# The two token mixers of a fused layer stack: the first values' slot multiplied first, four query and key units behind it

### Which function is being tuned?

```python
def token_mixer(h, w_in, w_out, lam_params, subln_gain, layer):
    proj = h @ w_in                      # 256 x 1024 by 1024 x 3072: 24 column blocks of 128
    qa, ka, va, qb, kb, vb, qc, kc, vc = jnp.split(proj, idx, axis=-1)
    o_a = dilated_attention(qa * HEAD_DIM ** -0.5, ka, va)          # 6 heads
    o_b = differential_attention(qb1, qb2, kb1, kb2, vb, lam)       # 4 heads, two maps each
    o_c = stick_breaking_attention(qc * HEAD_DIM ** -0.5, kc, vc)   # 6 heads
    mixed = jnp.concatenate([from_heads(o_a), from_heads(o_b), from_heads(o_c)], axis=-1)
    return mixed @ w_out

def second_block(x, ...):
    for layer in range(DEPTH):           # DEPTH = 2
        x = x + 0.5 * rmsnorm(swiglu(rmsnorm(x, g[0]), ...), g[1])
        x = x + rmsnorm(token_mixer(rmsnorm(x, g[2]), ...), g[3])
        x = x + 0.5 * rmsnorm(swiglu(rmsnorm(x, g[4]), ...), g[5])
    return x
```

### What does the change do?

The slot of blocks 6 and 7 (the first values) moves from fourth to first in the order of the slots. Behind it come the units of blocks 2, 3, 0 and 1, then the first scores; the units of blocks 4 and 5 follow one at a time, one ahead of the first transposes and one ahead of the third scores. The lists of ScalarE and VectorE are put in the same order, the wait for the input's chunks moves to the values' product, and VectorE waits for the row of the norm behind the values' eviction.

```diff
-MIX_SLOTS = [((2, 3), "qk", (2, 3)), ((0, 1), "qk", (0, 1)), ((4, 5), "qk", (4, 5)), ((6, 7), "v", (0, 1)), ...
+MIX_SLOTS = [((6, 7), "v", (0, 1)), ((2, 3), "qk", (2, 3)), ((0, 1), "qk", (0, 1)), ((4, 5), "qk", (4, 5)), ...
 # ScalarE
-                projected(0, 4)
+                projected(0, 6)
                 numerators(0)
-                projected(4, 6)
+                projected(6, 7)
                 transposed(0)
                 numerators(1)
-                projected(6, 8)
+                projected(7, 8)
                 numerators(2)
 # VectorE
                 inverse(i)
+                low(u0 + 4)
+                evicted(1)
+                low(u0 + 5)
                 dve.wait_ge(*at("norm_row", i))
-                evicted(0)
-                evicted(1)
-                low(u0 + 4)
-                low(u0 + 5)
                 evicted(2)
                 low(u0 + 6)
+                low(u0 + 7)
                 evicted(3)
-                low(u0 + 7)
+                low(u0 + 8)
+                evicted(4)
+                low(u0 + 9)
+                evicted(5)
                 if n == 0:
                     dve.wait_ge(M.sem("alibi_loaded"), 16)
                     lambdas()
                 dve.wait_ge(*at("lambda_part", "ready", n))
                 pair(0)
-                low(u0 + 8)
-                low(u0 + 9)
-                evicted(4)
-                evicted(5)
                 low(u0 + 10)
+                evicted(6)
+                low(u0 + 11)
                 pair(1)
-                low(u0 + 11)
                 evicted(7)
                 low(u0 + 12)
                 pair(2)
 # TensorE
-                        feature_major(B[PB2[kind, b]][:, 0:T], U, i if unit == 0 else None).then_inc(s_used, 1)
+                        feature_major(B[PB2[kind, b]][:, 0:T], U).then_inc(s_used, 1)
...
                             for k in range(KD):
+                                if unit == 0:
+                                    input_part(i, k)
                                 last = three(o, lambda x: H[x][:, k, t * P:(t + 1) * P], lambda y: wide[y][:, k], k == 0, k == KD - 1)
...
                 products(0, 2)
                 norm_sum(i)
-                products(2, 4)
+                products(2, 6)
                 scores(0)
-                products(4, 6)
+                products(6, 7)
                 values(0)
                 scores(1)
-                products(6, 8)
+                products(7, 8)
                 scores(2)
                 weighted(0)
                 values(1)
```

More of the change, by code:

```diff
@@ L183 @@
 YB = [{(t, h): 2 * t + h for t in range(4) for h in range(2)}, {(t, h): 4 + 2 * t + h for t in range(2) for h in range(2)}]
-MIX_SLOTS = [((2, 3), "qk", (2, 3)), ((0, 1), "qk", (0, 1)), ((4, 5), "qk", (4, 5)), ((6, 7), "v", (0, 1)), ((9, 11), "qk", (6, 8)), ((8, 23), "v", (2, 7)),
+MIX_SLOTS = [((6, 7), "v", (0, 1)), ((2, 3), "qk", (2, 3)), ((0, 1), "qk", (0, 1)), ((4, 5), "qk", (4, 5)), ((9, 11), "qk", (6, 8)), ((8, 23), "v", (2, 7)),
              ((10, 12), "qk", (7, 9)), ((13, 14), "v", (3, 4)), ((15, 18), "qk", (10, 13)), ((16, 19), "qk", (11, 14)), ((17, 20), "qk", (12, 15)), ((21, 22), "v", (5, 6))]
```

### What did one profiled run look like?

The page is one execution under the profiler, slowest core; times in us unless marked ns, Lnnn a source line. Parts: engine busy times, 40 slices in busy tenths (PEclk is TensorE's granted clock), DMA queues, the critical chain, the costliest instruction groups (busy, mean ns, idle before and its releaser), DMA issues.

```text
span 1475.4 us, 22102 instructions
## 1 busy us (share of the span) xinstructions
PE 1435.2 (97%) x8111; PEld 1170.5 (79%) x8111; DVE 982.1 (67%) x1631; ACT 702.3 (48%) x1206; POOL 68.0 (5%) x91
## 2 busy tenths in 40 slices
PE   5999989999999999999999999999999999999998
PEld 3878746877856888888978888888888898788887
DVE  2588325264337677777687777777777876877776
ACT  3433146232245444465565444464444756644444
POOL 0200220010101000000010000000000001000000
PEclk9999999999999999999999999999999999999999
DMA  9622165254315666556444665555666544355662
GB/s 334 201 86 86 57 221 197 86 189 144 115 58 185 200 202 192 176 181 172 143 125 129 200 202 184 175 182 171 198 200 198 161 140 144 129 171 171 199 200 85
DMA packets 197717, 243.02 MB, mean 165 GB/s; under 512 B 4464, under 2 KB 179088, under 8 KB 197520
## 3 DMA queue, kind: packets, MB, share of 16 engines
q1 hardware_dynamic: 194560, 229.43, 48.8%
q0 software_dynamic: 2512, 10.56, 2.0%
q10 hardware_dynamic: 576, 2.10, 0.4%
HBM read 241.02 MB, written 1.05 MB: 164 GB/s over the span
## 4 chain that ended last, share of the span: by engine, by line
PE 90%; DMA 3%; DVE 3%; ACT 2%; issue 1%; SPq 0%; POOL 0%; DVEq 0%; ACTq 0%; POOLq 0%
PE bank L1771 40%; PE bank L2261 20%; PE bank L2262 10%; PE bank L1887 5%; DMA weight_ring<-in_w_ada 2%; PE bank L2167 2%; DMA weight_ring<-in_w_ffn_up 1%; PE bank L1749 1%; PE bank L2112 1%; DVE input_split L1400 1%; PE bank L2032 1%; PE bank L2137 1%; DVE weights_low L1365 1%; PE bank L2121 1%; PE bank L1765 1%
## 5 line engine op out<-in xcount | busy, mean ns | idle before, releaser
L2261 PE MATMUL bank<-input_split,weights_high 128*128 128x512 f32 x1344 | 479.6, 399 | 2.2 <-DVE input_split L1400 1.9
L1365 DVE TENSOR_TENSOR weights_low<-weight_ring,weights_high 128x1024 fp32r<-128x1024 f32 x328 | 393.8, 1223 | 128.3 <-ACT weights_high L885 127.7
L885 ACT ACTIVATE weights_high<-weight_ring 128x1024 fp32r<-128x1024 f32 x328 | 335.4, 1049 | 104.7 <-PE bank L1771 62.1
L2262 PE MATMUL bank<-input_split,weights_low 128*128 128x256 f32 x1344 | 377.1, 281 | 0.0
L2261 PEld LDWEIGHTS bank<-input_split,weights_high 128*128 128x128 f32 x1344 | 252.5, 188 | 66.3 <-issue 2.7
L2262 PEld LDWEIGHTS bank<-input_split,weights_low 128*128 128x128 f32 x1344 | 253.8, 189 | 3.0
L1771 PE MATMUL bank<-weights_high,hidden_high 128*128 128x512 f32 x352 | 138.0, 392 | 2.4 <-DVE hidden_low L1474 2.4
L1771 PE MATMUL bank<-weights_low,hidden_high 128*128 128x512 f32 x352 | 137.9, 392 | 0.0
L1771 PE MATMUL bank<-weights_high,hidden_low 128*128 128x512 f32 x352 | 137.0, 389 | 0.0
L953 ACT ACTIVATE silu_gate<-gate_sum 128x256 f32<-128x256 f32 x88 | 36.8, 418 | 206.2 <-DVE gate_sum L1452 203.4
L1771 PE MATMUL bank<-input_split,weights_high 128*128 128x256 f32 x640 | 117.9, 286 | 1.3 <-DVE input_split L1400 1.1
(11 more groups left out here) (327 smaller groups left out, 2076.2 us busy)
## 6 DMA issues: line engine op xcount, KB each, us to landing
weight_ring<-in_w_ffn_gate SPq DMA_DIRECT2D x44, 1024.0 KB, 5.3
weight_ring<-in_w_ffn_up SPq DMA_DIRECT2D x44, 1024.0 KB, 5.3
weight_ring<-in_w_ffn_down SPq DMA_DIRECT2D x44, 1024.0 KB, 4.9
weight_ring<-in_w_in SPq DMA_DIRECT2D x32, 1024.0 KB, 5.4
weight_ring<-in_w_ada SPq DMA_DIRECT2D x24, 1024.0 KB, 6.9
weight_ring<-in_w_out SPq DMA_DIRECT2D x16, 1024.0 KB, 5.0
weight_ring<-in_w_in SPq DMA_DIRECT2D x24, 512.0 KB, 5.1
gain_row<-in_norm_gains POOLq DMA_DIRECT2D x6, 512.0 KB, 4.5
```

The source lines that it names most:

```text
L885: A(unit_in(WH, U), unit_source(U), ACT.Copy).then_inc(s_high, 1)
L1365: TTn(unit_in(WL, U), unit_source(U), unit_in(WH, U).bitcast(F32), ALU.subtract).then_inc(s_low, 1)
L2261: mm(b[:, :].rearrange("p (h n) -> p h n", h=2), unit_in(WH, U)[:, k, :], HX[:, k, :, :], start=(k == 0), stop=False, skip_group_check=True)
L2262: last = mm(b[:, 0:T], unit_in(WL, U)[:, k, :], HH[:, k, :], start=False, stop=(k == KD - 1), skip_group_check=True)
```

### How fast was the old version?

| | |
|---|---|
| median of 3 runs | 1479.31 us (1478.02 to 1480.59) |
| the profiled execution's own time | 1477.26 us |
| its span in the profile | 1475.4 us |
| TensorE matmul busy (PE) | 1435.2 us, 97% |
| TensorE weight load busy (PEld) | 1170.5 us, 79% |
| VectorE busy (DVE) | 982.1 us, 67% |
| ScalarE busy (ACT) | 702.3 us, 48% |
| share of TensorE in the chain that ended last | 90% |

### What was expected?

TensorE was taken to bound the kernel; about 2.0 us added in each of two mixers, some 0.2 us of each absorbed, gave +3.5 us on 1479.3 us, or 1482.8 us, with a range of 1479.8 to 1485.0 us.

### What happened to the run time?

New time over old: 1.0024, so close to no change.

The change made the kernel slower by a quarter of a per cent: 1482.84 us (median of 20 runs, 1479.19 to 1486.57) against 1478.74 us before (20 runs), a ratio of 1.0024 with a 95% interval of 1.0016 to 1.0032. The medians are 4.1 us apart; the ratio stands for 3.5 us. The profiled execution's span is 1478.9 us, against 1475.4 before.

A forecast was written before the change was run, and what follows sets the result against it.

The forecast's parts named there:

- That TensorE bounds the stretch: First steps of a mixer: TensorE hardly waits, its one visible wait being 0.34 us ahead of the second scores.
- nothing is won ahead of the first scores: Ahead of a mixer's first scores: no gain, since TensorE did not wait there; the values' product awaits the same input chunks.
- The second scores: TensorE arrives 3.7 us after the first scores, VectorE's eviction comes after 4.9 us: a wait of 1.2 us.
- The third scores: 3.8 us of TensorE work against 4.9 us for low half, second pair and eviction: a wait of 1.1 us.
- About 2.0 us in each mixer: Two mixers: 2.3 us added and 0.34 us removed in each, some 0.2 us of each absorbed by small later waits.
- The other way that the forecast allowed for: First pair: VectorE finishes within 3.7 us, only the 0.34 us wait goes, twice; about 1478.6 us; no separate chance given.

### Why was the prediction right?

The change cost time because TensorE had one unit of work (the product of 128 weight columns with the input, 2.88 us) and six transposes (0.80 us) between the first and the second attention scores, where VectorE and ScalarE needed 4.8 us in series (671.95 to 676.75 us): the pair (bias and softmax of a pair of attention maps), one low half (the subtraction that prepares a later unit's weights) and the eviction of the unit that the next scores read. In the kernel after, TensorE idles 0.90 us at the second scores and 0.72 us at the third in the first mixer, and 0.90 and 0.71 us in the second, by the rows of its timeline; the mixers grew by 1.6 and 2.1 us. With two units there instead, and the values' slot still first, the kernel took 0.9984 (0.9974 to 0.9993) of the time of before, so the place of the values' slot is not the cause; with the work spaced well it is a small gain. With one unit there in the old order of slots it took 1.0065 (1.0046 to 1.0084): the same waits, one of 1.01 us that this edit brought by itself, and a lower granted clock (0.991 to 0.996 in its runs, 0.996 to 0.998 in 16 of the 23 runs of before).

Point by point:

- That TensorE bounds the stretch, and that the change can only add or remove its waits: right. Its busy time went from 1435.2 to 1436.1 us and its matmuls stayed at 8111. Right too that nothing is won ahead of the first scores: the same work took the same 22.75 us.
- The second scores: a wait of 1.2 us was forecast, from 4.9 us of VectorE's chain against 3.7 us of TensorE's work. From the first scores to the second 5.97 us passed for 4.60 us of work (the scores' own 0.92 us counted), so 1.4 us. The chain measured 4.80 us; the forecast put at nothing the handovers at its ends, 0.14 us from the end of the first scores (671.81) to the first bias and 0.10 us from the eviction to the second scores. With the eviction alone put ahead of the low half the distance fell to 5.00 us, so 0.97 us of it was that low half.
- The third scores: 1.1 us was forecast, and 4.70 us passed for 3.80 us of work, so 0.9 us. The forecast let the low half ahead of the second pair, 1.18 us, outlast the second scores, 0.92 us, beside which it runs. It began 0.19 us before them (676.66 against 676.85) and ended with them (677.79 against 677.77), so it held nothing up.
- About 2.0 us in each mixer, 0.2 us of it absorbed later: in the sum right (3.5 us forecast, 3.5 us in the span), in its parts less so. The absorbed part is in the trace: a wait of 0.16 us ahead of the first weighted sum before the change is gone after it (680.98 and 682.40 us). But the first mixer lost 1.6 us and the second 2.1. The forecast read its durations from the first mixer only and took the second as equal. There, ScalarE's switch to the exponential's table, 1.28 us, stands in the chain between the scores and the first exponential; in the first mixer an earlier exponential had already loaded it. With the load put one unit earlier in ScalarE's list the second mixer was 0.8 us shorter, and 1.3 us were left of its loss.
- That the time came out at the forecast to a tenth is in part luck. The second scores cost 0.2 us more than forecast and the third 0.2 us less, the first mixer lost a little less than forecast and the second more, and the forecast started from 1479.3 us, the median of three runs before, where twenty runs gave 1478.74.
- The other way that the forecast allowed for, that VectorE would finish its chain within TensorE's 3.7 us: VectorE did enter the first pair without delay (0.27 us idle, waiting for the scores), but the chain alone, 4.8 us from there, is longer than 3.7, so an early start of VectorE does not help.

On the table load, the Trainium skill's page "ScalarE: Activation LUTs", section "What ACT_TABLE_LOAD costs", gives about 1283 ns for the load and about 1380 ns of drain, 2.66 us for a switch. The trace agrees on the first (1.28 us) and not on the second: the high half ended at 1179.37 us, the load began at 1179.38 and the next activation at 1180.68, so the switch cost 1.3 us here.

The Trainium skill's page "Perfetto Trace Analysis", section "Optimization Strategy", says to find the gaps on the engine that is to be kept busy, to find which instruction updates the semaphore that ends them, and to make that dependency start sooner or complete faster. The trace agrees: the gap of 0.90 us ended at an eviction, and the eviction moved forward by one low half closed it.

### What carries over to other kernels?

Between a step of the bottleneck engine and the next step that reads its result through other engines, count the work that the bottleneck has left against the other engines' whole series, with everything that stands in their lists ahead of the operation that is waited for; spreading work evenly over the gaps loses when the series is longer than each even share. Where a gap cannot be made longer, order the lists so that the operand of the next step is produced and evicted before the long series starts: with the unit for the third scores multiplied and evicted ahead of the second pair, 3.91 us passed there for 3.80 us of work, with one unit in the gap. And read a repeated stretch in each of its occurrences: the second mixer had a table load in its chain that the first had not, which cost nothing behind two units and 0.8 us behind one.

### What did the runs show of the hardware?

In the profiled execution of the kernel with one unit between the steps in the old order, the granted clock fell inside the first mixer. Its windows of two microseconds from 672 us on, with columns stretch, length, busy time of PE, PEld, DVE, ACT and POOL, granted clock, DMA share and GB/s:

```profile
672.00:674.00 2.00, 1.05 (x7) 0.62 (x6) 1.84 (x6) 1.76 (x5) 0.00 (x0) 1.00 0.89 238
674.00:676.00 2.00, 1.25 (x8) 0.76 (x8) 1.79 (x3) 0.46 (x2) 0.00 (x0) 0.75 0.54 163
676.00:678.00 2.00, 2.00 (x10) 1.87 (x9) 1.33 (x9) 1.15 (x5) 0.00 (x0) 0.50 0.52 84
678.00:680.00 2.00, 2.00 (x17) 2.00 (x16) 1.30 (x6) 0.72 (x4) 0.00 (x0) 0.89 1.07 377
```

TensorE was busy for 1.05 us of the first window, in the waits at the transposes, and for 1.25 us of the second, in the wait at the second scores; there the granted clock fell, it was 0.50 in the third, the level of 1.2 GHz, and 0.89 in the fourth. That mixer took 131.1 us, the second one of the same execution, at a clock of 1.00, 129.7 us; from the second to the third scores 6.07 us passed in the first and 4.70 in the second. So the fall went with 1.4 us. The waits alone do not say why it fell: in the second mixer TensorE idled as long at the same steps (0.47, 0.36 and 0.91 us, against 0.44, 0.36 and 0.90 in the first) and the clock stayed at 1.00, as it did in both mixers of the kernel after. What made the difference stays open, as does where the clock fell in the other executions, of which only the mean is known.
